# Adding the residual by an accumulating transfer that GpSimd issues, in place of an add on GpSimd

**Trace summary.** How to read it: one execution, slowest core, us unless ns; L and a number is a source line. 1 busy time by engine, 2 the same in 40 slices (tenths; PEclk the granted TensorE clock), 3 DMA queues, 4 the chain that set the end, 5 groups by cost and what they waited for, 6 DMA issues and landing times.

```text
span 2548.0 us, 60095 instructions; the slowest of 8 cores (2521.3 to 2548.0 us)
## 1 busy us (share of the span) xinstructions
PE 1933.3 (76%) x18689; PEld 1550.1 (61%) x18689; DVE 1793.1 (70%) x3923; ACT 1295.6 (51%) x2743; POOL 1163.5 (46%) x1876
## 2 busy tenths in 40 slices
PE   0240788888888888888877888888888888888864
PEld 0130566676666666666665667666666666666743
DVE  0320777777777777777766777788777777777764
ACT  0110455665555555555554555555566555555533
POOL 0010455454555555455543545455555455554533
PEclk9865889999999999999997989999999999999886
DMA  5798311111111111111134111111111111111071
GB/s 71 198 83 1 92 59 51 51 39 47 51 39 47 51 48 37 51 51 51 51 35 34 55 51 35 51 51 51 51 51 48 38 51 46 39 51 51 18 33 47
DMA packets 106774, 131.16 MB, mean 51 GB/s; under 512 B 70880, under 2 KB 76128, under 8 KB 106464
## 3 DMA queue, kind: packets, MB, share of 16 engines
q1 hardware_dynamic: 106464, 127.33, 23.8%
HBM read 91.52 MB, written 35.79 MB: 50 GB/s over the span
## 4 chain that ended last, share of the span: by engine, by line
PE 43%; DVE 20%; issue 16%; SPq 6%; POOL 4%; ACT 4%; DMA 3%; another core or an unknown queue 1%; DVEq 1%; ACTq 0%; POOLq 0%
PE ps_pP L538 18%; PE ps_pO L707 9%; DVE sb_accq L894 6%; SPq L478 3%; DMA sb_xres<-w_in 3%; PE ps_pG L620 3%; PE ps_pG L630 2%; PE ps_pP L569 2%; PE ps_pG L624 2%; DVE sb_yt L1024 2%; DVE sb_qm L950 2%; DVE sb_rv L974 1%; POOL sb_GTs L1122 1%; DVE sb_S L991 1%
## 5 line engine op out<-in xcount | busy, mean ns | idle before, releaser
L538 PE MATMUL ps_pP<-sb_hT,sb_w_in_bf 128*128 128x256 bf16 (+1 forms) x8448 | 1115.2, 284 | 129.2 <-DVE sb_w_in_bf L850 74.1
L538 PEld LDWEIGHTS ps_pP<-sb_hT,sb_w_in_bf 128*128 128x128 bf16 x8448 | 827.2, 103 | 264.6 <-issue 139.5
L894 DVE SCALAR_TENSOR_TENSOR sb_accq<-sb_pre,sb_cqw_t,sb_accq 128x256 f32<-128x256 f32 (+1 forms) x1188 | 593.6, 555 | 107.2 <-POOL sb_accq L1079 106.7
L967 DVE TENSOR_TENSOR sb_tm<-ps_pG,sb_tm 128x512 bf16<-128x512 f32 x390 | 268.0, 687 | 236.7 <-PE ps_pG L630 224.7
L797 ACT CAST sb_pm<-ps_pG 128x512 bf16<-128x512 f32 x390 | 227.9, 584 | 152.1 <-PE ps_pG L620 151.9
L1079 POOL TENSOR_SCALAR sb_accq<-sb_pre,sb_cqw_t 128x256 f32<-128x256 f32 (+1 forms) x396 | 197.1, 510 | 229.3 <-ACT sb_pre L759 226.7
L766 ACT ACTIVATE sb_qkvT<-sb_accq 128x512 bf16<-128x512 f32 (+1 forms) x198 | 123.7, 625 | 298.1 <-DVE sb_accq L894 298.0
L800 ACT CAST sb_qm<-ps_pG 128x512 bf16<-128x512 f32 x325 | 194.8, 599 | 0.0
L759 ACT COPY sb_pre<-ps_pP 128x512 f32<-128x512 f32 (+1 forms) x198 | 114.4, 578 | 152.6 <-PE ps_pP L538 148.9
L620 PE MATMUL ps_pG<-sb_pm,sb_qm 128*128 128x128 bf16 x1560 | 154.3, 222 | 35.3 <-ACT sb_qm L800 20.6
L630 PE MATMUL ps_pG<-sb_tm,sb_pm 128*128 128x128 bf16 x1560 | 152.0, 220 | 31.2 <-DVE sb_tm L967 31.2
(11 more groups left out here) (144 smaller groups left out, 3506.7 us busy)
## 6 DMA issues: line engine op xcount, KB each, us to landing
sb_xt<-xp SPq DMA_DIRECT2D x32, 1024.0 KB, 5.0
sb_xres<-xp SPq DMA_DIRECT2D x64, 512.0 KB, 4.2
yp<-sb_xres SPq DMA_DIRECT2D x64, 512.0 KB, 2.9
sb_xres<-w_in SPq DMA_DIRECT2D x22, 512.0 KB, 7.6
sb_yt<-w_in SPq DMA_DIRECT2D x10, 512.0 KB, 7.6
sb_xres<-w_out SPq DMA_DIRECT2D x5, 512.0 KB, 18.2
sb_yt<-w_out SPq DMA_DIRECT2D x3, 512.0 KB, 6.9
sb_xres<-sg SPq DMA_DIRECT2D x4, 256.0 KB, 3.9
```

The lines of the kernel that those rows point to most:

```text
L538: ins = e.matmul(bank(kind, b, k)[:, hf * nt(b):(hf + 1) * nt(b)], lhsT=w_in_bf[:, kk, c * 128:(c + 1) * 128], rhs=hT[b % 2][:, kk, 0:nt(b ...
L894: e.scalar_tensor_tensor(out=av[:, c], in0=pv[:, c, :, j:j + ln], scalar=cqw_t[:, c0 + c, j:j + 1], in1=av[:, c], op0=ALU.mult, op1=ALU.ad ...
L967: e.tensor_tensor(out=tsum(t, x)[:], in0=heads(pG[2]), in1=tsum(t, x - 1)[:], op=ALU.add).then_inc(s["lte"], 1)
```

**Starting point.**

- median of three runs: 2559.94 us
- the profiled execution, its own time: 2549.61 us
- its span on the slowest core (core 5): 2548.0 us
- spans of the eight cores: 2521.3 to 2548.0 us
- PE, DVE, ACT, POOL busy: 76%, 70%, 51%, 46%

**Task.**

```
h    = rmsnorm(x, ln_pre)
proj = h @ w_in                       # 4104 columns: B_a C_a X_a Z_a | q k v | Z_g | a_dec | b_beta
y_a  = B_a * conv3(C_a * X_a) * silu(Z_a)
q,k,v = silu(conv4(qkv)); q,k = l2norm(q), l2norm(k)
o, S = gated_delta_rule(q, k, v, g, beta, S0)      # 4 heads x 128, state 128 x 128 a head
y_g  = rmsnorm(o, gdn_norm_w) * silu(Z_g)
out  = concat(y_a, y_g) @ w_out
y    = x + rmsnorm(out, ln_post)
```

**Change tried.**

`yn` writes its result straight into a half of `xres` and not into `yt`. The stage `xres` on SP is gone. `yadd` on POOL is now a DMA that POOL issues: it reads the tile's rows of x from HBM and adds them to what stands in that half of `xres`. The store waits until that DMA has landed (`d_xr`), where it waited for POOL's add. What `xres` waited for on SP (`d_so`, and the store of the half two tiles ago, `d_y`) is now waited for by `yn` on DVE.

```diff
-        add(c + (4 if t else 20), 8, "xres", t)
...
-                elif st == "xres":
-                    w.wait_ge(s["d_so"], 64)
-                    w.wait_ge(s["d_y%d" % (t % 2)], 16 * (t // 2))
-                    e.dma_start(out=xres[:, t % 2, :], in_=tile_rows(xp, xs, t)).then_inc(s["d_xr%d" % (t % 2)], 16)
                 elif st == "yst":
-                    w.wait_ge(s["yadd"], t + 1)
+                    w.wait_ge(s["d_xr%d" % (t % 2)], 16 * (t // 2 + 1))
                     e.dma_start(out=tile_rows(yp, ys, t), in_=xres[:, t % 2, :]).then_inc(s["d_y%d" % (t % 2)], 16)
...
                 elif st == "yn":
                     w.wait_ge(s["rstd2"], t + 1)
-                    w.wait_ge(s["yadd"], t)
+                    w.wait_ge(s["d_so"], 64)
+                    w.wait_ge(s["d_y%d" % (t % 2)], 16 * (t // 2))
                     for k in range(2):
-                        e.scalar_tensor_tensor(out=half(yt, k, 512), in0=pO[k][:], scalar=rstd2[t % 2][:, 0:1],
+                        e.scalar_tensor_tensor(out=xres[:, t % 2, k * 512:(k + 1) * 512], in0=pO[k][:], scalar=rstd2[t % 2][:, 0:1],
...
                 elif st == "yadd":
                     w.wait_ge(s["yn"], 2 * t + 2)
-                    w.wait_ge(s["d_xr%d" % (t % 2)], 16 * (t // 2 + 1))
-                    e.tensor_tensor(out=xres[:, t % 2, :], in0=yt[:], in1=xres[:, t % 2, :],
-                                    op=ALU.add).then_inc(s["yadd"], 1)
+                    e.dma_start(out=xres[:, t % 2, :], in_=tile_rows(xp, xs, t),
+                                accum_op=ALU.add).then_inc(s["d_xr%d" % (t % 2)], 16)
```

More of the change, by code:

```diff
@@ L388, in build_program @@
             sbs sbf s0 s1k s1q r ov s2 z s3o s3s s3x oo s32 ss32 osq sso fb ff rr fin mix out ysq va2a va2b rstd2
-            yn yadd""".split()
+            yn""".split()
         s = {n: es.enter_context(nc.semaphore("s_" + n)) for n in names}
```

**After the run.** The kernel now needs 2.6% less time.

The changed kernel takes 2492.07 us (median of 4 runs, 2490.81 to 2563.55), the kernel before on the same chip 2559.89 us. The ratio is 0.9739, with an interval of 0.971 to 0.9767: faster by 2.6%. The forecast was 2473, in a range of 2422 to 2570. It had the sign and the range right, and 19 us too large a gain.

A forecast was written before the change was run, and what follows sets the result against it. No engine was full; the chain ran through POOL's add in both kinds of tile. Odd tiles −40.5, even tiles −49.5 and the end +2.9 sum to −87 us, from 2559.9 to 2473 us, range 2422 to 2570.

The forecast's parts named there:

- The odd tile: Chain from POOL's add through `GTs`, tap, `xconv`, `rv` to PE moves up 1.35 us: 40.5 us over 30 tiles.
- D: How long one transfer issue holds POOL at the add's place; taken as 1.0 us, against the add's 2.35.
- The rival of another chain close behind: The change works but hardly reaches PE, as another chain stands just behind: half the gain, 2516 us, chance 0.08.
- The even tile: DVE's line 894, held by POOL's add, gets free; `rv` comes 1.65 us earlier: 49.5 us over 30 tiles.
- the prediction's own signs of being wrong: POOL held over 2.35 us, line 894 still held during the issue, or PE idle elsewhere with the two-tile period at 68.9.
- The end: At the last tile issue and landing, 1.0 + 4.2 us, replace the add's 2.35: +2.85 us, bounds +1.8 to about +8.
- PE's wait at line 660: Sign in the changed profile: total falls from 115.1 to about 85 us, 1.9 in odd and 0.9 in even tiles.
- No new wait: On DVE, `yn` now waits for the store two tiles ago and for state stores; claimed to cost no wait.
- The clock: Rival: PE's clock stays up after the odd tile's shorter idling, up to 3.4 us a tile; half gives 2422; chance 0.10.
- The hold stays: Rival: the issue takes about as long as the add and holds DVE, so no gain: 2564 us, chance 0.08.
- A long issue: Rival: a long issue on POOL between `qsq` and `GTs` holds DVE; at 4 us, 105 us lost, 2665; chance 0.14.

The follow-up runs named there:

- e1: Changed kernel with POOL's issue moved behind `GTs` (and, in odd tiles, the first tap): 2415.86 us, ratio 0.9522 to the kernel before.
- e3: Changed kernel with the accumulating transfer cut into two of 512 columns each: 2542.39 us, ratio 0.9939 to the kernel before.
- e7: Changed kernel, issue left in place, `GTs` of even tiles waiting for the first quarter of `rv`: 2453.84 us, ratio 0.9556 to the kernel before.
- e4: Changed kernel with a plain load of x into `yt` at the same place, nothing added: 2465.26 us, 0.972 of the kernel before.
- e2: Changed kernel without the transfer that adds x, output without x: 2422.7 us, ratio 0.9561 to the kernel before.
- e9: Changed kernel; odd tiles: issue behind `GTs` and taps; even tiles: issue in place, `GTs` waiting for `rv`'s first quarter: 2398.63 us, ratio 0.9467 to kernel before.

**Why the prediction was right in sign and too large in size.**

**The odd tile and D: right in the mechanism, and nearly in size.** D was taken as 1.0 from POOL's small work, and is 0.958. The chain `GTs`, tap, `xconv`, `rv`, PE moved up as one. By the parts of the period that is 1.31 us a tile, by PE's idle time 1.13, where 1.35 was forecast; the 0.18 us for which POOL now sits idle ahead of the issue was not in the working. The rival of another chain close behind didn't come.

**The even tile: the step that failed.** The working let the third instruction of line 894 run "from 1225.62 to 1226.10", during the issue, and put `GTs` at 1226.3, after the issue; so the only hold left would be in the second group. The premise on the issue was right (e1, e3, e7). The step that missed is the next one: that the instruction gets through in the gap. By its record `GTs` starts 0.68 us after the start of the issue (1195.63 against 1194.95), before the issue's own record ends, and the DVE instruction that began some 0.36 us ahead of it is held until `GTs` is over. So one of the prediction's own signs of being wrong came true, that the line is still held while the transfer is issued, though by `GTs` and not by the issue. In the sum: 1.65 was forecast and 0.64 found, 30 × 1.01 = 30 us. DVE's part of it can be read off: 3.60 − 3.26 = 0.34 in the first group and 1.68 − 1.26 = 0.42 in the second, 0.76 us together, and PE's idle time there fell by as much, 0.78 in the mean.

The prediction leaned there on the Trainium skill, "SBUF — State Buffer", section "SBUF: two separate sides", by which only a GpSimd instruction that reads SBUF shuts out such a DVE instruction. The runs agree: the issue doesn't (e7, 1.50 us for three), the add and `GTs` do. That section also says that the one that starts first has the ports for its whole length. Read from the starts in the records, the trace of the kernel after disagrees: DVE's began at about 1195.27 and `GTs` at 1195.63, and DVE's was held. In e4 it is the same, though there `GTs` starts only when the issue's record has ended (1190.01 against 1189.99): on the eight cores 240 instructions of line 889 began 0.21 to 0.36 us ahead of `GTs`, and all were held; in the changed kernel 219 of 230 that began 0.15 to 0.37 us ahead were. Where no issue stands ahead of `GTs`, the section's rule came out: in e1 and e2 an instruction of line 889 began 0.09 us ahead of `GTs` in 240 cases each, none was held, and `GTs` took 1.51 us instead of 1.27. The measurement decides: behind an issue, a VectorE instruction of this kind that begins within the last 0.36 us ahead of POOL's next reader of SBUF must be counted as held.

**The end.** Forecast +2.85 us with a landing of 4.2; the landing takes 5.5. The last issue and the last store of the kernel after:

```profile
2481.44 0.94 POOL L1163 DMA_DIRECT2D sb_xres<-xp  x1 [2.12 <-DVE sb_xres L1020]
...
2487.10 0.33 SPq L503 DMA_DIRECT2D yp<-sb_xres  x1
```

From the start of the issue to the store are 5.7 us, where an add of 2.35 stood: +3.3, within its bounds and small in the sum. e4 gives the reason: a plain transfer lands in 3.6, the addition costs the rest.

**The sum again**, with what was found: −30 × 1.31 − 30 × 0.64 + 3.3 = −55 us. The profiled executions differ by 2549.6 − 2491.9 = 58, the medians by 68, and the means of the eight cores' spans by 66.6. Of the 66.6, 55 lie in the two steady stretches (tiles 3 to 29 and 30 to 60), 8 before tile 3 and 5 at the change of sequence, for both of which the forecast had nothing; the end gives 3 back. So part of the closeness of 2473 to 2492 is luck: with 0.64 for the even tile the forecast's own sum gives 2503. Where the 8 and the 5 come from was not traced.

One number of the list of signs does not follow from the sum: PE's wait at line 660 in an even tile would be 2.32 − 1.65 = 0.67 and not 0.9, so the forecast for the total should have read 78 us and not 85. It was 75.6, with other shares: 2.18 and 0.18 where 1.92 and 0.67 follow from the sum.

**No new wait: right.** In the waits of the kernel after `yn` waits for nothing but `rstd2`, 9.2 us in all, and for no store.

**The rivals.** The clock didn't stay up in the odd tile. The stretches of 3 us behind the odd tile's gap in the kernel after (length, PE busy, granted clock, DMA share, GB/s):

```profile
1167.20:1170.20 3.00, 2.04 (x15) 0.61 0.44 175
1170.20:1173.20 3.00, 3.00 (x18) 0.50 0.00 0
```

It falls to 0.50, the lower level of 1.2 GHz, with 2.19 us of idle time as it did with 3.27, and also in e9, with 0.97, from 6 us behind the issue of an odd tile (1117.86):

```profile
1123.86:1126.86 3.00, 2.34 (x15) 0.50 0.44 175
```

Over the whole run the mean granted clock of the eight cores rose from 0.906 to 0.913. How much time that gave was not measured by itself; it can't be much, as PE's idle time alone gives 1.91 of the 1.95 us of the period.

"The hold stays" was half true: the wait did change its name, from the add to `GTs`, but it got shorter, and on the path it is found only in the even tile. "A long issue" would have decided from 2.35; the issue is 0.96, and e3 shows with two of them that this was the right thing to be afraid of.

**What to carry to other kernels.**

An accumulating transfer issued by GpSimd replaces an add at the price of about 1 us of GpSimd for 128 rows of 2 or 4 KB: it is worth it where the add is longer or holds VectorE, and it should be one transfer, not several. When an instruction that held another engine is taken out, look at what stands behind it in its queue: it moves up into the same place and can hold the same victim; moving the order by one or two places (e1) was worth nearly as much as the change itself. Put an issue where its engine sits idle ahead of a wait, and let what reads SBUF come after the other engine's urgent work (e9).

**What of the hardware was not expected.**

- The length of an issue on POOL: 0.958 us for 128 rows of 4 KB with an addition, 0.968 at the median for 128 rows of 2 KB with an addition (e3), 0.647 plain (e4). The addition counts and the bytes don't; the number of rows was never varied.
- Landing after an issue on POOL: 5.5 us with the addition, 3.6 without. The plain load that SP issued took 4.2.
- VectorE instructions on eight elements a partition are held too. Line 866 has one SBUF input; in the odd tile of the kernel after it starts 0.17 us into `GTs` (first fence), in e1 only at its end (second fence). The timelines of DVE:

```profile
1162.08 1.61 DVE L866 TENSOR_SCALAR sb_ne<-sb_e 128x8 f32<-128x8 f32 x1
```

```profile
1134.30 0.22 DVE L866 TENSOR_SCALAR sb_ne<-sb_e 128x8 f32<-128x8 f32 x1
```

- Open: whether `GTs` takes the ports before its record starts, or out of the hands of a VectorE instruction that is already running. In the kernel before, the held instruction got in between the add and `GTs` (it ended 0.28 us after the add, and `GTs` took 1.44 us instead of 1.27); behind an issue it didn't. In e1 and e2 `GTs` itself was the one to wait. That was not tried further.
